# Squaring the second layer's hidden tiles on ScalarE, and splitting the last weight chunks sooner

## What was changed

ScalarE squares its own rectified tile, where VectorE multiplied the rectified sums by that tile; ScalarE also gives the bank back. In the last stage both engines split up to `AHEAD` of down chunk 24 (that is, chunks 27, 28 and 30) before the last hidden tile, where they stopped at 27. Before the norm VectorE splits gate chunks 0 to 2 where it split only 0, and inside the norm it splits chunk 3 (the first of its two calls has nothing left to do) where it split 1 and 2. ScalarE splits up to gate chunk 3 before the root, where it stopped at 2, and chunk 4 between the turned quarters, where it split 3.

```diff
# ScalarE
                     act.activation(relu1[:, j % 2, :], ps[:, b, :], ACT.Relu).then_inc(relu_done, 1)
+                    act.wait_ge(relu_done, j + 1)
+                    act.sem_inc(free(job), 1)
+                    if j >= 2:
+                        full(act, ("h_turn", j - 2))
+                    act.activation(hsq[:, j % 2, :], relu1[:, j % 2, :], ACT.Square).then_inc(hsq_done, 1)
...
                 if j == UPS - 1:
-                    split(NTH["down1", 4 * j - 1])
+                    split(AHEAD[NTH["down1", 4 * j - 4]])
                 elif 0 < j < UPS:
                     split(AHEAD[NTH["down1", 4 * j - 1]])
-            split(NTH["gate1", 2])
+            split(NTH["gate1", 3])
             root(1)
             turned("x3_turn", range(2))
-            split(NTH["gate1", 3])
+            split(NTH["gate1", 4])
             turned("x3_turn", range(2, QUARTERS))
# VectorE
                         ahead(job)
-                    b = full(dv, job)
-                    dv.wait_ge(relu_done, j + 1)
-                    if j >= 2:
-                        full(dv, ("h_turn", j - 2))
-                    dv.scalar_tensor_tensor(out=hsq[:, j % 2, :], in0=ps[:, b, :], scalar=0.0, in1=relu1[:, j % 2, :],
-                                            op0=ALU.max, op1=ALU.mult).then_inc(hsq_done, 1)
-                    dv.wait_ge(hsq_done, j + 1)
-                    dv.sem_inc(free(job), 1)
                 if j == UPS - 1:
-                    split(NTH["down1", 4 * j - 1])
+                    split(AHEAD[NTH["down1", 4 * j - 4]])
                 elif 0 < j < UPS:
                     split(AHEAD[NTH["down1", 4 * j - 1]])
-            split(NTH["gate1", 0])
+            split(NTH["gate1", 2])
             dv.wait_ge(rescaled, 1)
-            token_norm(1, [("down1", c) for c in range(2)], "x3_turn", [NTH["gate1", 1], NTH["gate1", 2]])
+            token_norm(1, [("down1", c) for c in range(2)], "x3_turn", [NTH["gate1", 2], NTH["gate1", 3]])
```

## The program it belongs to

```python
def sq_relu_mlp(x, w1, w2):
    return jnp.square(jax.nn.relu(x @ w1)) @ w2

for i in range(DEPTH):
    h = mixer_i(x, ...)
    x = layer_norm(alpha * x + h, ln_mix_g[i], ln_mix_b[i])
    x = layer_norm(alpha * x + sq_relu_mlp(x, mlp_w1[i], mlp_w2[i]), ln_ffn_g[i], ln_ffn_b[i])
    gate = jax.nn.sigmoid(x @ ple_w_gate[i])
    x = x + gate * (p[i] @ ple_w_proj[i])
```

## Baseline

| | before |
|---|---|
| time, median of 3 | 672.96 us |
| the profiled execution's own time | 672.58 us |
| its span on the slowest core | 670.8 us |
| TensorE matmul busy | 656.5 us (98%) |
| VectorE busy | 459.0 us (68%) |
| ScalarE busy | 333.9 us (50%) |
| mean HBM traffic over the span | 212 GB/s |

### Profiler output for the unedited kernel

One profiled execution on the slowest core, in us unless ns is written; L12 is line 12 of the kernel. 1 busy time (PEld: TensorE's weight loads), 2 busy tenths in 40 slices (PEclk: granted clock), 3 DMA queues, 4 the chain that ended last, 5 costly groups with the idle time before them and its releaser, 6 DMA issues.

```text
span 670.8 us, 10265 instructions; the slowest of 8 cores (667.7 to 670.8 us)
## 1 busy us (share of the span) xinstructions
PE 656.5 (98%) x3884; PEld 601.5 (90%) x3884; DVE 459.0 (68%) x699; ACT 333.9 (50%) x533; POOL 60.7 (9%) x76
## 2 busy tenths in 40 slices
PE   7999999999999999999999999999999999999997
PEld 5788888999999999999999999999999657888876
DVE  3664443688627786645668887666477767989887
ACT  4522221266525654314357665554256557687754
POOL 0075463400001000000200000000000000000000
PEclk9999999999999999999999999999999999999999
DMA  8934336277722845568975676777567988899980
GB/s 243 319 103 151 112 107 127 56 230 231 235 96 65 289 147 164 184 217 283 299 267 155 199 241 221 247 222 228 185 241 211 316 297 273 275 332 335 327 277 32
DMA packets 40641, 143.21 MB, mean 213 GB/s; under 512 B 4816, under 2 KB 5888, under 8 KB 40592
## 3 DMA queue, kind: packets, MB, share of 16 engines
q1 hardware_dynamic: 38304, 135.55, 62.2%
q0 software_dynamic: 2288, 7.00, 4.4%
HBM read 141.22 MB, written 1.31 MB: 212 GB/s over the span
## 4 chain that ended last, share of the span: by engine, by line
PE 90%; DVE 4%; DMA 2%; issue 1%; ACT 1%; POOL 1%; SPq 0%; DVEq 0%; ACTq 0%
PE ps L723 22%; PE ps L698 12%; PE ps L727 10%; PE ps L740 5%; PE ps L744 5%; PE ps L743 5%; PE ps L824 4%; PE ps L828 4%; PE ps L829 4%; PE ps L871 3%; PE ps L875 3%; PE ps L874 3%; DMA raw<-in_x_feat 2%; PE ps L753 2%; PE ps L855 2%
## 5 line engine op out<-in xcount | busy, mean ns | idle before, releaser
L1568 DVE TENSOR_TENSOR wl<-raw,wh 128x1024 fp32r<-128x1024 f32 x115 | 142.1, 1249 | 33.0 <-ACT wh L1204 32.1
L1204 ACT ACTIVATE wh<-raw 128x1024 fp32r<-128x1024 f32 x115 | 120.2, 1055 | 86.7 <-PE ps L723 67.9
L723 PE MATMUL ps<-xw,wh 128*128 128x384 f32 x376 | 108.2, 360 | 1.1 <-DVE wl L1568 1.1
L727 PE MATMUL ps<-xw,wl 128*128 128x192 f32 x376 | 94.3, 251 | 0.0
L727 PEld LDWEIGHTS ps<-xw,wl 128*128 128x128 f32 x376 | 72.0, 192 | 0.2
L723 PEld LDWEIGHTS ps<-xw,wh 128*128 128x128 f32 x376 | 70.6, 188 | 1.4 <-issue 1.3
L723 PE MATMUL ps<-h,wh 128*128 128x384 f32 x216 | 62.4, 361 | 0.0
L727 PE MATMUL ps<-h,wl 128*128 128x192 f32 x216 | 54.6, 253 | 0.0
L824 PE MATMUL ps<-xs,wh 128*128 128x512 f32 x126 | 50.2, 399 | 2.0 <-DVE xs L1568 1.4
L829 PE MATMUL ps<-xs,wl 128*128 128x512 f32 x126 | 49.8, 395 | 0.0
L828 PE MATMUL ps<-xs,wh 128*128 128x512 f32 x126 | 49.7, 395 | 0.0
(11 more groups left out here) (351 smaller groups left out, 1516.6 us busy)
## 6 DMA issues: line engine op xcount, KB each, us to landing
raw<-in_down SPq DMA_DIRECT2D x41, 512.0 KB, 4.6
raw<-in_up SPq DMA_DIRECT2D x35, 512.0 KB, 6.5
raw<-in_w_g SPq DMA_DIRECT2D x16, 512.0 KB, 4.5
raw<-in_x_tok SPq DMA_DIRECT2D x16, 512.0 KB, 4.7
raw<-in_w_v SPq DMA_DIRECT2D x16, 512.0 KB, 4.6
raw_window<-in_up SPq DMA_DIRECT2D x9, 512.0 KB, 5.9
raw_window<-in_down SPq DMA_DIRECT2D x9, 512.0 KB, 8.9
raw<-in_w_q SPq DMA_DIRECT2D x8, 512.0 KB, 6.7
```

Of the source, the lines that this page charges most:

```text
L723: first = pe.matmul(ps[:, b, 0:2 * WIN], wh[s][:, w], x, start=k == 0, stop=False)
L727: mm = pe.matmul(ps[:, b, WIN:2 * WIN], wl[s][:, w], x[:, 0], start=False, stop=k == chunks * KT - 1)
L1204: act.activation(wh[slot][:], raw[r][:], ACT.Copy).then_inc(raw_hi, 1)
L1568: dv.tensor_tensor(lo, src, hi.bitcast(F32), ALU.subtract).then_inc(raw_lo, 1)
```

## On the chip

The kernel needs nearly the same time, 0.29% more.

The changed kernel takes 675.46 us in the median of 22 runs, against 672.99 us of 22 runs of the kernel before; the ratio is 1.0029, with a 95% interval of 1.0016 to 1.0042. That is about 2 us slower (0.0029 x 673), small but clear of the noise. In some executions, whatever the kernel, cores of one die or of both have a lower granted clock for long (0.81 over 100 us and more), and the run is slower; ratios leave out the worst of these runs, averages and counts of cores leave out all such dies, and what remains is called undisturbed.

What follows compares the result with a forecast made beforehand. TensorE was taken to bound the feed-forward loop, so only the end could move: gate product about 1.6 us later but 1.7 us shorter, perhaps 0.2 us more behind it, -0.3 us of 672.96, giving 672.7 us (671.2 to 674.4).

Steps and rivals of the forecast that it cites:

- TensorE bounds the loop: Feed-forward loop before the end: TensorE runs products back to back, so taking the 0.69 us squaring from VectorE does not shorten it.
- the square fits into ScalarE's slack there: Feed-forward loop: the replacement square on ScalarE, about 0.6 us, fits its slack; the squared tile should be ready somewhat earlier.
- the estimate of 0.6: Feed-forward loop: the replacement square on ScalarE was estimated to take about 0.6 us.
- the row of this wait: Last 126 us: TensorE waits for lower halves three times, 1.2 us in all; one placed before a product, two inside the gate product.
- Mean and variance come about 1.6 us later: Last norm: mean and variance, at 649.50 before, come about 1.6 us later, and the gate product begins later by that much.
- the last hidden tile's lower half 1.8 us later: Last stage: VectorE starts with chunks 27, 28 and 30, then makes this half about 1.8 us later than before.
- The gate product loses its stalls, about 1.7 us: Gate product: two stalls and one before its fourth chunk go, as two lower halves leave the norm; about 1.7 us shorter.
- 0.2 us behind it: Behind the gate's first half: calmer splits save perhaps 0.2 us more.
- The sum, -0.3 us: Whole kernel: -0.1 us at the gate's first half, perhaps 0.2 us more behind it, so -0.3 us of 672.96.
- The strongest way to the other side: Kernel end: gate chunk 3 not landed before the root, hidden tile held up; about 1 us each, 675 us; no own chance given.

## Afterwards

### Why the prediction was wrong

The forecast was 672.7 us, a hair faster, within 671.2 to 674.4. The kernel took 675.46 us, 0.29% slower (0.16 to 0.42%). "Within 1%" held, the direction and the range did not.

**The main cause of the slowdown is the square on ScalarE, about 1.1 us on every core; the second is TensorE's clock, which costs 1.5 us on the cores where it falls.** The new order of splits gains 0.8 us on an undisturbed core that keeps its clock, but little or nothing of that gain reached the kernel's time.

The square: ScalarE now squares before it makes the upper halves that the other two engines wait for. In the first stage that costs 0.75 us (4.09 us instead of 3.34 from the first rectified tile to the first hidden one, on every core). In the last stage VectorE has hardly a gap up to the norm and starts 0.4 us later, so mean and variance come 15.24 us after the last rectified tile and not 14.84, as with the new order and the square left on VectorE. From the first mean and variance of the layer to the end a core that keeps its clock needs 120.9 us in the kernel before, 120.1 us with the new order and the square on VectorE, and 121.2 us in the changed kernel. The times agree: the slowest core ends at 673.3 us in the mean over 29 undisturbed runs of the changed kernel, at 672.1 over 11 with the square left on VectorE (difference 1.2 us, 95% interval 0.6 to 1.8), and at 671.3 over 62 of the kernel before.

The clock: the new order puts two gate chunks in front of the last norm, and between the last down product and the first gate product TensorE has only short filler products (15 of 128 columns, to keep it busy), waits and two turned tiles, for 6.2 us instead of 5.1. On 10 of 22 undisturbed cores traced with 15 short fillers there, the granted clock then fell from 1.00 to 0.50, from 2.4 to 1.2 GHz, for 3 us or more of the gate product, which cost nine of these cores 1.5 to 1.6 us (12.0 us instead of 10.5 to the gate's first half) and one 2.2 us. In the kernel before none of eight did. Over the runs, 125 of 248 cores of the changed kernel had a mean granted clock of 0.997 or less, against 46 of 544 of the kernel before. All of its 29 undisturbed runs had at least one such core, where 33 of 62 of the kernel before had one; part of these are falls elsewhere. In the kernel's time the falls cost less than 1.5 us. With the new order, the square on VectorE and 18 filler products of 512 columns in place of 15 of 128, no core of eight fell in the gate product, and the slowest core ended at 671.4 us in the mean of 11 runs, where it was 672.1 with the short fillers: 0.7 us (0.1 to 1.3), or 0.5 us when each is taken against the kernel before beside it, as they ran on different chips. The ratios, 1.0008 (0.9989 to 1.0026) with short fillers and 1.0002 (0.9993 to 1.0012) with dense ones, overlap. In the changed kernel the same fillers kept the clock on eight of eight cores, but with five runs they show no gain in time (ratio 1.0043, 0.9997 to 1.009).

So of the 2 us about 1.2 go with the square, 0.5 to 0.7 with the clock, and little is left for the rest of the order (0.1 us, -0.4 to 0.7), each with a wide interval.

What in the longer stretch makes the clock fall is open. With the two gate chunks put back behind the norm, and the rest of the change kept, no undisturbed core fell. With the new order and the square on VectorE five of eight fell, with the square alone none of four: so it is the order. Filling the gap held the clock: 18 dense products on 16 of 16 cores, and 19 short ones, where they left no idle time, on six of six in one run; the one core of that run that fell had 0.75 us of idle time. Idle time is not enough by itself, since with dense fillers a core stood idle for 1.45 us and kept its clock, and 0.54 us did nothing in the kernel before with fewer fillers. Short fillers are not enough to lose it either. The Trainium skill, in "TensorE: Matmul & The Clock Gate", Part 1 (The HAM clock gate), describes the lower clock as the default that activity releases, judged in windows that run freely beside the kernel. The traces agree as to the two levels (0.50 and 1.00, on undisturbed cores), and in that cores with the same instructions part ways, three of one run keeping the clock and five losing it.

Point by point:

- *TensorE bounds the loop, and the square fits into ScalarE's slack there.* Right between the first hidden tile and the last rectified one (73.3 us before and after), wrong in the first stage, and this is the step that failed first. With the square moved alone, every core took 4.1 us instead of 3.3 from the first rectified tile to the first hidden one. In that stage ScalarE has the square (0.63 us, near the estimate of 0.6) and the rescaling of the residual in front of the next two upper halves, and TensorE waited 1.37 us for that pair where it had waited 0.62. The forecast had the row of this wait (three waits, 1.2 us in all, the longest 0.6) but put the three at the wrong products: 0.24 us before a down product and 0.33 us in the gate product are two of them, the other 0.33 us in the gate product belongs to another row, and the longest, 0.62 us right behind the first rectified tile, was never looked at. Cost: 0.75 us on every core.
- *Mean and variance come about 1.6 us later.* Right: 15.24 us after the last rectified tile against 13.60. With the gate chunks put back it was 13.93, so two gate chunks make 1.3 us of it. The forecast has the last hidden tile's lower half 1.8 us later, and it came 1.8 us later (5.75 us after the last rectified tile, 3.95 before); it did not say that 0.4 us of this hangs on the square.
- *The gate product loses its stalls, about 1.7 us.* Right in kind, a little small: 12.34 to 10.47 us, 1.87 us, on cores that keep the clock, and 0.2 us behind it (5.96 to 5.76), as forecast.
- *The sum, -0.3 us.* For the tail of an undisturbed core it was right, 1.64 - 1.87 - 0.20 = -0.43 us. With the first stage it is +0.3 us. It took the clock as given: no term, and no rival, asked what a longer wait does to TensorE's clock, though the kernel carries fillers at that very place. That is the second step that failed.
- *The strongest way to the other side: gate chunk 3 not landed and the last hidden tile held up, about 1 us each, for 675 us.* The 675 us is close to the measured 675.46 by luck. TensorE did wait for the last hidden tile, but the wait cost 0.3 us. Late chunks came on single cores: mean and variance up to 1.1 us later still (16.32 against 15.24 us), with ScalarE waiting 0.2 to 1.1 us at a time for gate chunks, and for chunks 1 and 2, not only 3. They are the likely reason why the order with dense fillers, 0.8 us ahead on its best cores, gave no faster time than before; that was not tried by itself.

### What to carry to other kernels

Read an engine's slack stage by stage, the first and the last above all, where one-off work stands; an average over the alike stages between hides it. And look up where each wait of a row lies before building on it. Work moved in front of a chain that TensorE waits for does not only shift its start: ask what TensorE then has to do meanwhile, and read the granted clock behind that stretch on every core, as a fall on near half of eight cores is a fall in nearly every run. Last, work pulled ahead needs its data earlier too, so compare its new place with the time at which its transfer lands.

### What the runs showed that was not expected

- The same instructions on eight cores gave either 10.5 or 12.0 us for the gate's first half, with nothing between (one core took 12.7); a core that fell ran products 0.43 us apart instead of 0.23.
- 15 fillers of 128 columns, back to back by the records (30 records in 3.51 us, "busy" throughout) and followed by about 1 us of idle time, did not hold the clock on 10 of 22 cores in the new order; 18 fillers of 512 columns in 4.26 us did, on all sixteen cores looked at, and 19 short ones on all six that had no idle time behind them.
- TensorE's clock also fell for some 3 us soon after the start, on seven cores in the traces of five kernels, the one before among them. In the kernel before, cores with a mean clock of 0.997 or less ended 2.7 us later than the others in the mean (46 and 498 cores), which is more than the whole effect of this change.
- The kernel before needs fewer fillers than it has: with 11 for 15, all cores reached the gate's first half 0.13 us sooner after mean and variance, since the turned tile no longer queued behind them (ratio 0.9995, 0.9972 to 1.0018).
- ScalarE's square of 128x512 took 0.63 us, VectorE's form of it 0.69 us, and the square added no table load (7 before and after).
